# Two float32r halves for the stick-breaking triangle and ones products, and one page copy in three on VectorE

## The chip, the cores and the metric

The kernel runs on one core of a Trainium2 chip. The metric is device time in microseconds, the median of several executions of the whole program. The core's engines each run their own instruction queue in order and meet at semaphores: TensorE (PE in the rows; PEld is its weight load), VectorE (DVE), ScalarE (ACT), GpSimd (POOL) and SyncE (SP), which here only issues DMAs. TensorE writes only to PSUM, which has eight banks of 512 float32 columns.

## The reference, cut to what matters

The program is one step of a decoder layer: input projection, windowed attention, stick-breaking attention, output projection, cross attention and an MLP. Only the stick-breaking attention (mixer B) is changed. For every head and 128-query block it computes

```
z = einsum('bqhd,bkhd->bhqk', q, k) * HEAD_DIM ** -0.5 + sb_bias
log_1mb = where(causal, log_sigmoid(-z), 0)                 # = -softplus(z)
suffix = cumsum(log_1mb, axis=keys, reverse=True) - log_1mb
a = where(causal, exp(log_sigmoid(z) + suffix), 0)
out = einsum('bhqk,bkhd->bqhd', a, v)
```

There are 8 heads, 1024 prompt tokens that attend to each other, and 8 samples of 8 new tokens, each over 2048 cached keys in 16 pages of 128 rows that a page table names.

## The kernel before

All weights and activations are float32. The large products of the projections and the MLP are already made of float32r halves: a value is rounded to float32r (the high half, H in the names) and the rest is kept as a second float32r tensor (the low half, L), and three products H*H, H*L, L*H replace one float32 product. In the stick-breaking stage all products are plain float32, which TensorE runs as two passes, so each shows as two MATMUL records.

The stage walks 48 steps, `t` = 0 to 47. A step is one pair of heads (`j`), one half of the queries (`c`, 512 columns) and one block of 128 keys (`b`, from the last causal block down to 0). Blocks on the diagonal need fewer query columns: the widths of twelve successive steps are 128, 256, 384, 512, 128, 256, 384, 512, 512, 512, 512, 512, on average 384. For each of the two heads (`e` = 0, 1), a step does this:

- `pair_scores` (PE, L1387): scores into a PSUM bank. There are two sets of banks, for even and odd `t`.
- `pair_clamp` (DVE, L2262): adds the bias, clamps at 30, result in SBUF.
- `pair_log` (ACT, L1799 and L1800): Exp, then Ln(1 + x), both heads in one instruction each.
- `pair_softplus` (DVE, L2276): softplus, into `spb`, which has two buffers.
- `pair_exponent` (PE, L1400 and L1406): adds to the scores, in PSUM, the product of a constant triangle `negtri` with softplus (the suffix sum within the key block), and of a constant matrix of minus ones, `negones`, with the running sum `Rp` over later key blocks. This is the cumulative sum of the reference.
- `pair_weigh` (ACT, L1810): Exp of the result, the attention weights.
- `pair_values` (PE, L1418): weights times values.
- `pair_running` (DVE, L2293 to L2298): adds softplus to the running sum for the next step.

TensorE is software-pipelined by one step: in step `t` it issues `pair_scores(t + 1)`, `pair_exponent(t)` and `pair_values(t - 1)`.

The samples' 128 cached pages ride along. Every three steps (a cycle; `r = t % 3`, `m = t // 3`) the stage takes eight pages. Each page of keys is turned by TensorE into one PSUM bank, `KB` (`turn_page`, L1430, four transposes), and copied from there to SBUF by `page_keys` (ACT, L1793); there is one such bank, so a turn waits for the copy of the page before. A step has up to three pages, called early, middle and late (`page_slots`): none, 0, 1 at r = 0; 2, 3, 4 at r = 1; 5, 6, 7 at r = 2. The other sample work is spread over the cycle: scores of the eight pages at r = 0 (L1452, then `sample_in` on DVE and a transposition on PE); at r = 1 clamp, log (`sample_log`, L1816 and L1817 on ACT), softplus (`sample_softplus`, L2328 on DVE), running sums (`sample_running`, L2339 and L2342 on DVE) and the triangle and ones products (`sample_exponent`, L1471 and L1473 on PE); at r = 2 the weights (`sample_weigh`, L1824 on ACT) and the values (L1493 on PE). In this stage the order of the work is that of the Python loops at the end of each engine's block.

GpSimd computes nothing in this stage: it has issued the loads of the stage's operands and of the first gates, and waits.

Of the kernel before, what the change touches and what calls it, by code (L numbers as in the profile page):

```python
# [15 lines left out]
P = 128  # L16
D = 1024
# [44 lines left out]
def hybrid_decoder_kernel(nc, ins, outs, scratch):  # L62
# [168 lines left out]
    with ExitStack() as ctx:  # L231
# [138 lines left out]
        spb = cut(RX, 1024, 2, 2, 512)  # L370
# [4 lines left out]
        aN = cut(RX, 8192, 512)  # L375
        SBX = 8 * TOK + TT * SBW
# [16 lines left out]
        def overlay(*parts):  # L393
# [3 lines left out]
            for name, start, *dims in parts:  # L397
                if start > at:
# [9 lines left out]
                                               ("wL", 25600, 2, 2048), ("hidH", 29696, 2, 2, TOK), ("hidL", 34048, 2, 2, TOK))  # L408
        hT = cut(PA, 8704, KT, TOK)
# [31 lines left out]
        s_mem = sem("memory_inputs_landed")  # L441
# [8 lines left out]
        s_cqw = sem("cross_query_weights_landed")  # L450
        s_cow = sem("cross_output_weights_landed")
        s_kml = sem("memory_keys_and_values_landed")
        s_cs = sem("cross_scores_ready")
        s_cr = sem("cross_maximum_read")
        s_cm = sem("cross_negated_maximum_ready")
        s_cp = sem("cross_probabilities_ready")
        s_cz = sem("cross_inverse_ready")
# [21 lines left out]
        s_tml = sem("sample_bias_landed")  # L479
# [19 lines left out]
        s_wlg = sem("denominator_logarithm_ready")  # L499
# [20 lines left out]
        s_pg = sem("page_numbers_landed")  # L520
# [8 lines left out]
        s_bsp = sem("pair_softplus_ready")  # L529
        s_bR = sem("pair_running_sum_ready")  # L530
# [116 lines left out]
        def _(sp):  # L647
# [26 lines left out]
            for n, (_, hf, kv, x, bs) in enumerate(chunks[0:NWC]):  # L674
# [11 lines left out]
                if n == 3:  # L686
                    sp.wait_ge(s_tmo, 16)
                    sp.dma_start(Ts, sample_bias).then_inc(s_tml, 16)

            sp.wait_ge(s_wo, 1)  # L690
            sp.wait_ge(s_pg, 16)
# [64 lines left out]
            sp.dma_start(wcq.rearrange("p (k n) -> p k n", k=KT), cols(w_cq, 0, GW)).then_inc(s_cqw, 16)  # L756
# [3 lines left out]
            sp.dma_start(kmT, key_rows.rearrange("c p m -> p c m")).then_inc(s_kml, 16)  # L760
            sp.dma_start(vmr, p_memv[0, 0].rearrange("(t p) h d -> p t (h d)", p=P)).then_inc(s_kml, 16)
            for n in range(NWC, len(chunks)):
                if n == NWC + 4:
                    mlp_weights(0)
                    mlp_weights(1)
                    sp.dma_start(wco, cols(w_co, 0, D, 2)).then_inc(s_cow, 16)
# [16 lines left out]
        def _(gp):  # L783
# [161 lines left out]
            for i in range(KT):  # L945
                if i >= 2:
                    gp.wait_ge(s_ml, i - 1)
                for j in range(2):
                    gp.dma_start(sg[:, i % 2, j, :], gate_rows[j, i]).then_inc(s_gl[i % 2], 16)
# [11 lines left out]
        def _(pe):  # L961
# [379 lines left out]
            def cross_project(j):  # L1341
                t = order_mlp[j]
                n = NEWK if t == TT - 1 else P
                if j == 0:
                    pe.wait_ge(s_cow, 16)
                else:
                    pe.wait_ge(s_coe, t + 1)
                    pe.wait_ge(s_xa, 2 * TT + j)
# [13 lines left out]
            def cross_attention():  # L1362
# [3 lines left out]
                pe.wait_ge(s_kml, 32)  # L1366
# [29 lines left out]
            def pair_exponent(t):  # L1396
                lo = lo_of(t)
                pe.wait_ge(s_bsp, t + 1)
                for e in range(2):
                    last = pe.matmul(zbank(t, e)[:, lo:512], negtri[:, :], spb[:, t % 2, e, lo:512], start=False,  # L1400
                                     stop=first_of(t), skip_group_check=True)
                if not first_of(t):
                    pe.wait_ge(s_bR, sum_no[t - 1] + 1)
                    at = lo_of(t - 1)
                    for e in range(2):
                        last = pe.matmul(zbank(t, e)[:, at:512], negones[:, :], Rp[:, place(t) % 2, e, at:512], start=False,  # L1406
                                         stop=True, skip_group_check=True)
# [56 lines left out]
            def sample_exponent(k):  # L1464

                pe.wait_ge(s_zsp, k + 1)
                if k == 0:
# [3 lines left out]
                pe.matmul(bank(ZS)[:, :], negtri[:, :], spS[:, :], start=False, stop=False, skip_group_check=True)  # L1471
                pe.wait_ge(s_zR, k)
                pe.matmul(bank(ZS)[:, :], negones[:, :], RS[:, 1:5, :].rearrange("p y n -> p (y n)"), start=False, stop=True,  # L1473
                          skip_group_check=True).then_inc(s_zx, 1)
# [31 lines left out]
            def stick_breaking():  # L1506
                pair_scores(0)
# [58 lines left out]
            pe.wait_ge(s_cqw, 16)  # L1566
# [994 lines left out]
```

## Time and profile before

| | us |
|---|---|
| median of 3 runs | 2541.44 (2536.69 to 2545.6) |
| the profiled execution | 2538.77 |
| its span, first to last instruction | 2536.9 |
| stick-breaking stage, first to last step | about 910 to 1344 of the span |

The profile page gives, for each group of instructions, a count, the busy time, the mean duration of one, and the idle time of the engine just before them with what ended it. A MATMUL's duration includes filling and draining the array, so two successive ones overlap; the pace of a stream is read from the distance between starts. The windows view gives the busy time of each engine in a stretch and the granted TensorE clock (PEclk, 1.00 is 2.4 GHz, 0.50 is 1.2 GHz).

### The profile page before, as it was taken

How to read it: one execution, taken by the hardware profiler on the slowest of the kernel's cores; microseconds unless marked ns; L12 is line 12 of the kernel's file. 1: busy time of each engine (PE TensorE's matmuls, PEld its weight loads, DVE VectorE, ACT ScalarE, POOL GpSimd, SP SyncE). 2: the span in 40 equal slices, each digit the busy share in tenths (PEclk: the TensorE clock that was granted, in tenths of full speed). 3: DMA queues.
4: the chain of work that ended last, by engine and by line, in shares of the span. 5: the costliest groups of instructions: out<-in, count | busy, mean ns of one | idle time of the engine just before them, and what ended most of it. 6: DMA issues, size and time to landing. Idle time of an engine off the chain costs nothing.

```text
span 2536.9 us, 32586 instructions
## 1 busy us (share of the span) xinstructions
PE 2265.7 (89%) x13604; PEld 1837.5 (72%) x13604; DVE 903.5 (36%) x1270; ACT 649.1 (26%) x1016; POOL 101.8 (4%) x188
## 2 busy tenths in 40 slices
PE   6899999999676579898989987788999999999998
PEld 5899999999545444444445665457888988888897
DVE  5301011121116434454454322173344334334435
ACT  4211111111221145455451012152111111111112
POOL 2300010010200000000000000000000000000000
PEclk9999999999987679999999998799999999999999
DMA  6577762111660444554553401301111111111111
GB/s 208 188 259 263 236 230 69 50 51 46 255 231 1 179 122 145 160 160 147 153 156 126 162 17 40 109 1 42 34 35 50 50 34 50 51 34 34 50 34 71
DMA packets 146132, 274.61 MB, mean 108 GB/s; under 512 B 10921, under 2 KB 83394, under 8 KB 145218
## 3 DMA queue, kind: packets, MB, share of 16 engines
q1 hardware_dynamic: 129874, 181.50, 22.4%
q10 hardware_dynamic: 2656, 46.80, 5.5%
q0 software_dynamic: 13456, 44.23, 4.9%
q8 instruction: 108, 1.77, 0.3%
q14 instruction: 38, 0.31, 0.0%
HBM read 244.72 MB, written 73.77 MB: 126 GB/s over the span
## 4 chain that ended last, share of the span: by engine, by line
PE 76%; DVE 9%; ACT 7%; DMA 4%; issue 3%; POOL 1%; PEldq 0%; PEld 0%; ACTq 0%; SPq 0%; DVEq 0%
PE psum L1599 12%; PE psum L998 11%; PE psum L1002 11%; PE psum L1000 11%; PE psum L979 4%; PE psum L1430 2%; PE psum L1387 2%; PE psum L1493 1%; PE psum L1287 1%; PE psum L1288 1%; PE psum L1286 1%; PE psum L1252 1%; PE psum L989 1%; PE psum L1352 1%; PE psum L1452 1%
## 5 line engine op out<-in xcount | busy, mean ns | idle before, releaser
L998 PE MATMUL psum<-h0H,w0H 128*128 128x368 f32 (+1 forms) x1080 | 238.9, 330 | 0.0
L1002 PE MATMUL psum<-h0H,w0L 128*128 128x368 f32 (+1 forms) x1080 | 237.1, 328 | 0.0
L1000 PE MATMUL psum<-h0L,w0H 128*128 128x368 f32 (+1 forms) x1080 | 237.0, 328 | 0.0
L2521 DVE TENSOR_TENSOR xt<-psum,xt 128x1024 f32<-128x1024 f32 x144 | 174.6, 1221 | 138.4 <-PE psum L1599 138.4
L1599 PE MATMUL psum<-wH,hidH 128*128 128x512 f32 (+1 forms) x576 | 179.6, 393 | 11.4 <-DVE xt L2521 11.4
L1002 PEld LDWEIGHTS psum<-h0H,w0L 128*128 128x128 f32 x1080 | 185.6, 188 | 0.0
L1000 PEld LDWEIGHTS psum<-h0L,w0H 128*128 128x128 f32 x1080 | 185.6, 188 | 0.0
L998 PEld LDWEIGHTS psum<-h0H,w0H 128*128 128x128 f32 x1080 | 184.5, 188 | 0.1
L1599 PE MATMUL psum<-wH,hidL 128*128 128x512 f32 (+1 forms) x576 | 177.7, 390 | 0.0
L1599 PE MATMUL psum<-wL,hidH 128*128 128x512 f32 (+1 forms) x576 | 177.4, 389 | 0.0
L1000 PE MATMUL psum<-hTL,wH 128*128 128x368 f32 x744 | 163.3, 328 | 0.0
L1002 PE MATMUL psum<-hTH,wL 128*128 128x368 f32 x744 | 163.3, 328 | 0.0
L998 PE MATMUL psum<-hTH,wH 128*128 128x368 f32 x744 | 163.3, 328 | 0.0
L2160 DVE TENSOR_TENSOR w0L<-RA,w0H 128x1024 fp32r<-128x1024 f32 x46 | 56.3, 1224 | 276.1 <-ACT w0H L1650 276.0
L2512 DVE TENSOR_TENSOR PA<-PA 128x1088 f32<-128x1088 f32 x32 | 41.4, 1293 | 268.0 <-ACT PA L1945 268.0
L1887 ACT CAST wH<-PA 128x2048 fp32r<-128x2048 f32 x32 | 61.0, 1907 | 282.7 <-PE psum L1599 282.7
L1599 PEld LDWEIGHTS psum<-wH,hidH 128*128 128x128 f32 (+1 forms) x576 | 103.2, 182 | 40.7 <-DVE xt L2521 17.7
L998 PEld LDWEIGHTS psum<-hTH,wH 128*128 128x128 f32 x744 | 128.2, 188 | 2.0
L1000 PEld LDWEIGHTS psum<-hTL,wH 128*128 128x128 f32 x744 | 127.9, 188 | 0.0
L1002 PEld LDWEIGHTS psum<-hTH,wL 128*128 128x128 f32 x744 | 127.9, 188 | 0.0
L1599 PEld LDWEIGHTS psum<-wL,hidH 128*128 128x128 f32 (+1 forms) x576 | 104.7, 182 | 26.6
L1599 PEld LDWEIGHTS psum<-wH,hidL 128*128 128x128 f32 (+1 forms) x576 | 104.7, 182 | 26.0
(307 smaller groups left out, 3158.8 us busy)
## 6 DMA issues: line engine op xcount, KB each, us to landing
RA<-in_cache_sb_k SPq DMA_DIRECT2D x128, 256.0 KB, 2.9
RA<-in_cache_sb_v SPq DMA_DIRECT2D x128, 256.0 KB, 3.0
RA<-in_w_in SPq DMA_DIRECT2D x46, 512.0 KB, 5.9
PA<-in_w_up SPq DMA_DIRECT2D x16, 1024.0 KB, 5.1
PA<-in_w_down SPq DMA_DIRECT2D x16, 1024.0 KB, 4.9
out<-in_cache_win_k ACTq DMA_DIRECT2D x8, 2040.0 KB, 9.7
out<-in_cache_win_v ACTq DMA_DIRECT2D x8, 2040.0 KB, 15.2
RA<-in_cache_win_k SPq DMA_DIRECT2D x26, 512.0 KB, 7.6
```

Source lines behind the costliest of these rows:

```text
L979: last = pe.matmul(out, w, rhs[:, k, a:b], start=(k == 0), stop=(k == len(lhs) - 1))
L989: last = pe.matmul(out, w, rhs[:, k, a:b], start=(k == 0), stop=(k == len(lhs) - 1))
L998: pe.matmul(out, wh, rhs_high[:, k, a:b], start=(k == 0), stop=False)
L1000: pe.matmul(out, wh, rhs_low[:, k, a:b], start=False, stop=False)
L1002: last = pe.matmul(out, wl, rhs_high[:, k, a:b], start=False, stop=(k == len(high) - 1))
L1387: last = pe.matmul(zbank(t, e)[:, lo:512], kbT[HD * e:HD * (e + 1), j, b * P:(b + 1) * P], qbT[HD * e:HD * (e + 1), j, c * 512 + lo:(c + 1 ...
L1430: last = pe.transpose(bank(KB)[:, p * P:(p + 1) * P], kpg[:, n % KR, p * P:(p + 1) * P], ident[:, :])
L1599: last = pe.matmul(psum[0:n, at + 512 * b:at + 512 * b + 512], st[:, (c - 1) % 2, k, t * P:t * P + n], mv[:, k, 512 * b:512 * b + 512], st ...
L1887: nc.scalar.copy(wH[:, n % 2, :], raw[:, i % 2, :]).then_inc(s_wh, 1)
L2160: nc.vector.tensor_tensor(w0L[:, n % 2, :], w0[:, n % 2, :], w0H[:, n % 2, :].bitcast(F32), ALU.subtract).then_inc(s_wl, 1)
L2512: nc.vector.tensor_tensor(hid[:, :], hid[:, :], hid[:, :], ALU.mult).then_inc(s_hq, 1)
L2521: nc.vector.tensor_tensor(xt[0:n, t, :], psum[0:n, at:at + 1024], xt[0:n, t, :], ALU.add).then_inc(s_ev, 1)
```

## The change

Triangle and ones products (of the pairs, and of the samples from the second block on) become two float32r products each: constant times high half, then constant times low half. The constants `negtriR` and `negonesR` are float32r copies that GpSimd makes once before the stage. The halves come from:

- softplus of a pair: high half by a ScalarE copy, `pair_high`; low half by a VectorE subtraction, `pair_low`. `spb`, `spH` and `spL` have one buffer each;
- running sum of a pair: both halves on GpSimd, `running_split`;
- softplus and running sum of the samples: both halves on GpSimd, `sample_split`.

The Exp, Ln and the waits on them go by head instead of by pair. The late page's copy moves from ScalarE to the end of VectorE's step, `late_page_keys`. The second and later gate loads, issued by GpSimd, move from before the stage to behind its last split. Beside this, several semaphores are merged or replaced (page numbers with sample bias; memory inputs with cross attention's inputs, for which SyncE gets two waits; four short waits of ScalarE and VectorE on themselves use the engine's common counter).

```diff
@@ GpSimd, before and in the stage
-            for i in range(KT):
+            nc.gpsimd.tensor_copy(negtriR[:, :], negtri[:, :]).then_inc(s_ngr, 1)
+            nc.gpsimd.tensor_copy(negonesR[:, :], negones[:, :]).then_inc(s_ngr, 1)
+            def running_split(t):
+                k, lo, n = place(t), lo_of(t), sum_no[t]
+                b = (k + 1) % 2
+                gp.wait_ge(s_bR, n + 1)
+                if t >= 1:
+                    gp.wait_ge(s_bc, t)
+                nc.gpsimd.tensor_copy(RpH[:, b, :, lo:512], Rp[:, b, :, lo:512]).then_inc(s_bRw, 1)
+                gp.wait_ge(s_bRw, 2 * n + 1)
+                nc.gpsimd.tensor_tensor(RpL[:, b, :, lo:512], Rp[:, b, :, lo:512], RpH[:, b, :, lo:512].bitcast(F32),
+                                        ALU.subtract).then_inc(s_bRw, 1)
+            def sample_split(k):
+                gp.wait_ge(s_zsp, k + 1)
+                gp.wait_ge(s_zx, k)
+                nc.gpsimd.tensor_copy(spSH[:, :], spS[:, :]).then_inc(s_zw, 1)
+                gp.wait_ge(s_zw, 2 * k - 1)
+                nc.gpsimd.tensor_tensor(spSL[:, :], spS[:, :], spSH[:, :].bitcast(F32), ALU.subtract).then_inc(s_zw, 1)
+                gp.wait_ge(s_zR, k)
+                R = RS[:, 1:5, :].rearrange("p y n -> p (y n)")
+                nc.gpsimd.tensor_copy(RSH[:, :], R).then_inc(s_zRw, 1)
+                gp.wait_ge(s_zRw, 2 * k - 1)
+                nc.gpsimd.tensor_tensor(RSL[:, :], R, RSH[:, :].bitcast(F32), ALU.subtract).then_inc(s_zRw, 1)
+            for t in range(NP):
+                m, r = divmod(t, 3)
+                if t in sum_no:
+                    running_split(t)
+                if r == 1:
+                    sample_split(m + 1)
+            gp.wait_ge(s_bc, NP)
+            for i in range(1, KT):
...
@@ TensorE, pair_exponent and sample_exponent
-                pe.wait_ge(s_bsp, t + 1)
                 for e in range(2):
-                    last = pe.matmul(zbank(t, e)[:, lo:512], negtri[:, :], spb[:, t % 2, e, lo:512], start=False,
-                                     stop=first_of(t), skip_group_check=True)
+                    pe.wait_ge(s_bh, 2 * t + e + 1)
+                    pe.matmul(zbank(t, e)[:, lo:512], negtriR[:, :], spH[:, e, lo:512], start=False, stop=False,
+                              skip_group_check=True)
+                    pe.wait_ge(s_bw, 2 * t + e + 1)
+                    last = pe.matmul(zbank(t, e)[:, lo:512], negtriR[:, :], spL[:, e, lo:512], start=False, stop=first_of(t),
+                                     skip_group_check=True)
...
+                pe.wait_ge(s_zw, 2 * k)
+                pe.matmul(bank(ZS)[:, :], negtriR[:, :], spSH[:, :], start=False, stop=False, skip_group_check=True)
+                pe.matmul(bank(ZS)[:, :], negtriR[:, :], spSL[:, :], start=False, stop=False, skip_group_check=True)
+                pe.wait_ge(s_zRw, 2 * k)
...
@@ ScalarE
+            def pair_high(t):
+                lo = lo_of(t)
+                if t:
+                    act.wait_ge(s_bc, t)
+                for e in range(2):
+                    act.wait_ge(s_bsp, 2 * t + e + 1)
+                    nc.scalar.copy(spH[:, e, lo:512], spb[:, e, lo:512]).then_inc(s_bh, 1)
...
                 pair_weigh(t)
+                if t + 1 < NP:
+                    pair_high(t + 1)
                 if middle is not None:
                     page_keys(middle)
-                if late_ is not None:
-                    page_keys(late_)
@@ VectorE
+            def pair_low(t):
+                lo = lo_of(t)
+                if t:
+                    dve.wait_ge(s_bc, t)
+                for e in range(2):
+                    dve.wait_ge(s_bh, 2 * t + e + 1)
+                    nc.vector.tensor_tensor(spL[:, e, lo:512], spb[:, e, lo:512], spH[:, e, lo:512].bitcast(F32), ALU.subtract
+                                            ).then_inc(s_bw, 1)
+            def late_page_keys(n):
+                dve.wait_ge(s_bkt, n + 1)
+                if n >= 8:
+                    dve.wait_ge(s_zq, n // 8)
+                nc.vector.tensor_copy(ktp[:, n % 8, :], bank(KB)[:, :]).then_inc(s_bktv, 1)
...
                 pair_running(t)
+                pair_low(t)
                 if t >= 2:
                     pair_output(t - 2)
                 if t + 1 < NP:
...
                 if r == 1:
                     sample_softplus(m + 1)
                     sample_running(m)
+                if page_slots(t)[2] is not None:
+                    late_page_keys(page_slots(t)[2])
```

On ScalarE, this is a step with r = 1 in the wide part, from the step's log to the next step's, before the change (L1799, L1800 log; L1816, L1817 sample log; L1810 weights; L1793 page copies; `page_keys_turned` is TensorE's signal that a page stands in `KB`):

```order
L1799 ACTIVATE RA<-RA 128x1024 [waits pair_scores_clamped]
L1800 ACTIVATE RA<-RA 128x1024 [waits scalar_chain]
L1816 ACTIVATE RQ<-RQ 128x512 [waits sample_scores_clamped]
L1817 ACTIVATE RQ<-RQ 128x512 [waits scalar_chain]
L1810 ACTIVATE RA<-psum,sbb 128x512 [waits pair_values_added,pair_exponent_ready]
L1810 ACTIVATE RA<-psum,sbb 128x512
L1793 COPY RQ<-psum 128x512 [waits sample_scores_ready,page_keys_turned] x3
```

The same step after it (L1853, L1856 log; L1880, L1881 sample log; L1874 weights; L1864 the high half of the next step's softplus; L1846 page copies):

```order
L1853 ACTIVATE RA<-RA 128x512 [waits pair_scores_clamped] x2
L1856 ACTIVATE RA<-RA 128x512 [waits scalar_chain]
L1856 ACTIVATE RA<-RA 128x512
L1880 ACTIVATE RQ<-RQ 128x512 [waits sample_scores_clamped]
L1881 ACTIVATE RQ<-RQ 128x512 [waits scalar_chain]
L1874 ACTIVATE RA<-psum,sbb 128x512 [waits pair_values_added,pair_exponent_ready]
L1874 ACTIVATE RA<-psum,sbb 128x512
L1864 CAST spH<-RA 128x512 [waits pair_softplus_ready,pair_exponent_ready]
L1864 CAST spH<-RA 128x512 [waits pair_softplus_ready]
L1846 COPY RQ<-psum 128x512 [waits sample_scores_ready,page_keys_turned] x2
```

Of the three page copies in a row (middle, late, and the next step's early one) the late one has left, and the middle one now stands behind the two high halves.

On VectorE, after the change, the end of the same step and the beginning of the next (L2405 sample softplus; L2416, L2419 sample running sums; L2356 the late page; L2375 running sum; L2349 low halves; L2327 clamp):

```order
L2405 TENSOR_TENSOR RQ<-psum,RQ 128x512 [waits sample_running_sum_ready,sample_exponent_ready,sample_log_ready]
L2416 COPY RQ<-RQ 128x128 [waits sample_running_sum_ready]
L2419 TENSOR_TENSOR RQ<-RQ 128x128 [waits sample_softplus_ready,vector_chain]
L2419 TENSOR_TENSOR RQ<-RQ 128x128 [waits vector_chain] x3
L2356 COPY RQ<-psum 128x512 [waits sample_scores_ready,page_keys_turned]
L2375 TENSOR_TENSOR RA<-RA 128x1024 [waits pair_running_sum_split,pair_running_sum_ready,pair_softplus_ready]
L2349 TENSOR_TENSOR spL<-RA,spH 128x512 [waits pair_softplus_high_ready,pair_exponent_ready]
L2349 TENSOR_TENSOR spL<-RA,spH 128x512 [waits pair_softplus_high_ready]
L2327 TENSOR_SCALAR RA<-psum,sbb 128x512 [waits pair_softplus_ready,pair_scores_ready]
L2327 TENSOR_SCALAR RA<-psum,sbb 128x512
```

The rows L2356 and L2349 are new; before, the sample's last sum was followed at once by the running sum and the next clamp. The running sum, the low halves and the next step's clamp now all stand behind the wait for the late page.

On TensorE, after the change, the end of a step with r = 1 (L1468 values of the step before; L1522 to L1526 the samples' triangle and ones products, where one row each of L1471 and L1473 stood; L1480 the late page's turn; L1432 the scores of the next step but one; this stretch stands where these scores are 128 wide):

```order
L1468 MATMUL psum<-RA,RQ 64x512 [waits pair_weights_ready]
L1468 MATMUL psum<-RA,RQ 64x512
L1522 MATMUL psum<-spSH,negtriR 128x512 [waits sample_softplus_split,sample_softplus_ready]
L1523 MATMUL psum<-spSL,negtriR 128x512
L1525 MATMUL psum<-RSH,negonesR 128x512 [waits sample_running_sum_split]
L1526 MATMUL psum<-RSL,negonesR 128x512
L1480 MATMUL psum<-ident,RA 128x128 [waits page_keys_in_sbuf,k_page_landed0]
L1480 MATMUL psum<-ident,RA 128x128 x3
L1432 MATMUL psum<-RQ 128x128 [waits pair_weights_ready]
```

The late page's turn keeps its place behind the samples' products, and these now wait for GpSimd's splits.

## Rows read from the trace of the kernel before

**Rows 1.** Page head, then the windows view: stretch, busy us by engine, PEclk, DMA.
```profile
span 2536.9 us, 32586 instructions
...
920.00:1344.00 424.00, 376.64 (x2691) 197.56 (x2691) 195.19 (x391) 211.17 (x344) 0.00 (x0) 0.96 0.50 148
```

**Rows 2.** Source-line view, triangle and ones products: duration ns min/median/max, first and last start.
```profile
L1400 PE MATMUL psum<-RA,negtri x192: 275/592/697, 910.5 to 1335.7; 128*128 128x512 f32 x96, 128*128 128x128 f32 x32, 128*128 128x256 f32 x32, 128*128 128x384 f32 x32
...
L1406 PE MATMUL psum<-RA,negones x160: 272/486/593, 915.3 to 1337.4; 128*128 128x512 f32 x64, 128*128 128x128 f32 x32, 128*128 128x256 f32 x32, 128*128 128x384 f32 x32
...
L1473 PE MATMUL psum<-RQ,negones x32: 592/697/1222, 920.8 to 1333.9; 128*128 128x512 f32 x32
```

**Rows 3.** Waits, stretch 888 to 1344: total us, times, longest us.
```profile
ACT RQ L1793 <- PE psum L1430: 110.8, 82, 4.2
...
PE psum L1471 <- DVE RQ L2328: 20.3, 16, 2.3
```

**Rows 4.** Timeline, TensorE's pace: start us, us, engine, line, operation.
```profile
1119.05 0.19 PEld L1400 LDWEIGHTS psum<-RA,negtri 128*128 128x128 f32 x1 [0.24 <-issue]
...
1119.48 0.19 PEld L1400 LDWEIGHTS psum<-RA,negtri 128*128 128x128 f32 x1 [0.24 <-issue]
...
1500.81 0.39 PE L1287 MATMUL psum<-woL,mgH 128*128 128x512 f32 x1
1501.04 0.39 PE L1288 MATMUL psum<-woH,mgL 128*128 128x512 f32 x1
```

**Rows 5.** Groups by form, 888 to 1344: count, busy us, mean ns of one, idle before.
```profile
L1793 ACT COPY RQ<-psum 128x512 f32<-128x512 f32 x128 | 75.0, 586 | 110.8 <-PE psum L1430 110.8
...
L2342 DVE TENSOR_TENSOR RQ<-RQ 128x128 f32<-128x128 f32 x64 | 18.7, 292 | 2.2
...
L1817 ACT ACTIVATE RQ<-RQ 128x512 f32<-128x512 f32 x16 | 10.1, 630 | 0.5
...
L2262 DVE TENSOR_SCALAR RA<-psum,sbb 128x384 f32<-128x384 f32 x16 | 9.1, 612 | 11.8 <-PE psum L1392 11.8
...
L1810 ACT ACTIVATE RA<-psum,sbb 128x384 f32<-128x384 f32 x16 | 8.4, 578 | 2.5 <-PE psum L1406 2.5
...
L2306 DVE COPY RO<-psum 128x512 f32<-128x512 f32 x8 | 5.5, 683 | 0.6 <-PE psum L1418 0.6
...
L2298 DVE TENSOR_TENSOR RA<-RA 128x768 f32<-128x768 f32 x4 | 3.8, 951 | 0.0
...
L2298 DVE TENSOR_TENSOR RA<-RA 128x256 f32<-128x256 f32 x8 | 3.3, 417 | 0.0
...
L1799 ACT ACTIVATE RA<-RA 128x256 f32<-128x256 f32 x7 | 2.9, 418 | 16.0 <-DVE RA L2262 16.0
```

**Rows 6.** Timeline, 1124 to 1133: a copy, a turn between, and PE's r = 2 work.
```profile
1124.69 1.95 PE L1493 MATMUL psum<-RA 128*32 128x128 f32 x64
1124.80 0.59 ACT L1793 COPY RQ<-psum 128x512 f32<-128x512 f32 x1 [0.81 <-PE psum L1430]
...
1127.43 1.92 PE L1452 MATMUL psum<-RQ,qbb 128*32 128x512 f32 x16
...
1132.39 0.92 PE L1387 MATMUL psum<-RQ 64*128 64x384 f32 x4
```

**Rows 7.** Groups by form, whole span, of ScalarE's casts to float32r.
```profile
L1887 ACT CAST wH<-PA 128x2048 fp32r<-128x2048 f32 x32 | 61.0, 1907 | 282.7 <-PE psum L1599 282.7
...
L1856 ACT CAST woH<-PA 128x1024 fp32r<-128x1024 f32 x8 | 8.2, 1042 | 56.1 <-PE psum L1288 51.2 <-DMA PA<-in_w_out 4.9
```

**Rows 8.** Groups by form, whole span, of GpSimd's computing instructions.
```profile
L839 POOL TENSOR_SCALAR_AFFINE_SELECT newmask<-newmask 64x128 f32<-64x128 f32 x4 | 2.7, 680 | 0.6
...
L920 POOL MEMSET RA<- 128x512 f32 x1 | 0.6, 576 | 0.0
```

**Rows 9.** Windows view, around a wait for the samples' sums: PEclk before DMA share.
```profile
1031.00:1034.00 3.00, 3.00 (x8) 1.51 (x9) 0.36 (x1) 0.42 (x1) 0.00 (x0) 0.50 0.82 234
1028.00:1031.00 3.00, 1.51 (x3) 0.68 (x4) 2.79 (x10) 1.34 (x4) 0.00 (x0) 0.82 0.77 225
```

More of the change, by code:

```diff
@@ L1795, in pair_log @@
             def pair_log(t):
-                z = zb[:, :, lo_of(t):512]
-                act.wait_ge(s_bz, t + 1)
-                link(nc.scalar.activation(z, z, ACT.Exp))
-                nc.scalar.activation(z, z, ACT.Ln, bias=1.0).then_inc(s_bl, 1)
+                lo = lo_of(t)
+                for e in range(2):
+                    act.wait_ge(s_bz, 2 * t + e + 1)
+                    last = nc.scalar.activation(zb[:, e, lo:512], zb[:, e, lo:512], ACT.Exp)
+                link(last)
+                for e in range(2):
+                    nc.scalar.activation(zb[:, e, lo:512], zb[:, e, lo:512], ACT.Ln, bias=1.0).then_inc(s_bl, 1)
+            def pair_high(t):
+                lo = lo_of(t)
+                if t:
+                    act.wait_ge(s_bc, t)
+                for e in range(2):
+                    act.wait_ge(s_bsp, 2 * t + e + 1)
+                    nc.scalar.copy(spH[:, e, lo:512], spb[:, e, lo:512]).then_inc(s_bh, 1)
             def pair_weigh(t):
@@ L1827, in _ @@
             sample_log(0)
+            pair_high(0)
             for n in range(4):
@@ L2268, in pair_softplus @@
                 lo = lo_of(t)
-                dve.wait_ge(s_bl, t + 1)
-                if t >= 2:
-                    dve.wait_ge(s_bc, t - 1)
-                    done = [sum_no[x] for x in range(t - 1) if x in sum_no]
+                if t:
+                    dve.wait_ge(s_bw, 2 * t)
+                    done = [sum_no[x] for x in range(t) if x in sum_no]
                     dve.wait_ge(s_bR, done[-1] + 1)
@@ L2275, in pair_softplus @@
                     h = 2 * j + e
-                    last = nc.vector.scalar_tensor_tensor(out=spb[:, t % 2, e, lo:512], in0=zbank(t, e)[:, lo:512],
-                                                          scalar=sbb[:, h:h + 1], in1=zb[:, e, lo:512], op0=ALU.add,
-                                                          op1=ALU.max)
-                last.then_inc(s_bsp, 1)
+                    dve.wait_ge(s_bl, 2 * t + e + 1)
+                    nc.vector.scalar_tensor_tensor(out=spb[:, e, lo:512], in0=zbank(t, e)[:, lo:512], scalar=sbb[:, h:h + 1],
+                                                   in1=zb[:, e, lo:512], op0=ALU.add, op1=ALU.max).then_inc(s_bsp, 1)
+            def pair_low(t):
+                lo = lo_of(t)
+                if t:
+                    dve.wait_ge(s_bc, t)
+                for e in range(2):
+                    dve.wait_ge(s_bh, 2 * t + e + 1)
[6 more added lines that the diff above has]
+                nc.vector.tensor_copy(ktp[:, n % 8, :], bank(KB)[:, :]).then_inc(s_bktv, 1)
             def pair_running(t):
```

103 lines of the change are left out of this document (56 added, 47 removed).

## The prediction

> **What bounds the kernel now.** First the window of the stage: TensorE is busy for 377 of 424 us, VectorE for 195, ScalarE for 211, GpSimd not at all [rows 1]. Then the first and last start of the samples' ones product: 16 cycles of three steps from 920.8 to 1333.9, so 413 / 15 = 27.5 us a cycle [rows 2]. Then the waits: the largest are ScalarE's for page turns (111 us), which cost nothing while TensorE has work; TensorE's own is the wait at r = 1 for the samples' softplus, 20 us in 16 times [rows 3]. So the stage is TensorE's, but for a short chain through VectorE and ScalarE at r = 1.
>
> **What the change removes.** The line views count 192, 160 and 32 records of triangle, pair ones and sample ones products, and as many sample triangles as sample ones; two records make a float32 product [rows 2]. Weighted by their widths this is 81,920 columns, or 160 products of 512 columns. A float32 pass of 512 columns starts 0.43 us after the one before (1119.05 to 1119.48), a float32r product 0.23 us after (1500.81 to 1501.04) [rows 4]. Each product thus falls from two passes, 0.86, to two halves, 0.46: 160 x 0.40 = 64 us less work for TensorE, 4 us a cycle. If TensorE stayed the bound, a cycle would take 23.5 us. Float32r products of 128 and 256 columns are not in the trace; if two halves cost there what one float32 product did, the gain on 12,288 columns, 24 of the 160, would be missing: 10 us. Neither end enters the sum below, as TensorE is no longer the bound there.
>
> **What it adds: one chain through all engines.** In the orders after the change, ScalarE's copy of the middle page stands behind the high halves of the next softplus. TensorE turns the late page only when that copy has freed the bank. VectorE copies the late page ahead of the running sum and of the low halves, and behind these stands the next clamp, from which the next log, weights and high halves come. That closes a ring around one step, with only one step in it at a time. I take the mean width, 384, and count from the end of one step's low halves.
>
> - Clamp of the first head 0.61 [rows 5]. Then four Exp and Ln on ScalarE, each the mean of 0.42 at 256 and 0.63 at 512 columns, 0.52 [rows 5]: with an allowance of 0.04 at each handoff the last Ln ends at 2.85.
> - Two weights of 0.58, to 4.0 [rows 5]. Two high halves: a cast to float32r takes 1.04 for 1024 columns and 1.91 for 2048, so 0.85 a thousand, 0.50 for 384 [rows 7]: to 5.0. The softplus runs on VectorE under the second Ln and the weights.
> - Middle page copy 0.59 to 5.6 [rows 5]; 0.81 from the end of one copy to the start of the next, which is the turn [rows 6]: 6.4. Late copy, as any 512-column copy from PSUM on VectorE, 0.68 [rows 5]: 7.1.
> - Running sum 0.95 for two heads of 384 [rows 5], in 40 of 48 steps, 0.8: 7.9. Two low halves, between 0.42 at 256 and 0.95 at 768 columns of two SBUF operands, 0.55 each [rows 5]: 9.0.
>
> A step with r = 0 thus takes 9.0 us. At r = 2 the sample weights, 0.6, stand in ScalarE's queue: 9.6. TensorE's values and page scores (1.95 and 1.92) with the 384-wide scores (0.92) [rows 6] then lie between the late turn and the next triangle: the next clamp waits some 0.4 and the next weights 0.5, together 0.9.
>
> At r = 1 the chain goes through GpSimd. Sample log 2 x 0.63 behind the pair's, to 4.1 [rows 5], sample softplus 0.7, to 4.8. GpSimd then makes two casts and two subtractions of 512 columns in a row, and TensorE stands in the samples' products until the last of them, with the late turn behind. A GpSimd pass over 512 columns that only writes took 0.58 and a 128-column select 0.68 [rows 8]. A cast reads and writes, so I take 0.65; a subtraction has two operands, and between 0.58 and 4 x 0.68 = 2.7 I take twice the write, 1.15, nearer to the row of the same width. So 4.8 + 2 x (0.65 + 1.15) + handoffs = 8.55; the last two products 0.6, late turn 0.6, late copy 0.7, running sum 0.8, low halves 1.1: 12.4. Behind a wait of this kind TensorE ran at a granted 0.50, against 0.96 over the stage [rows 1, 9]. At that clock, the 1.2 GHz level, the products and the turn behind the wait take some 0.85 longer: 13.25.
>
> One more price is not in this trace, as GpSimd is idle in the stage: GpSimd and VectorE now read SBUF at the same moment. The samples' softplus releases GpSimd's cast and VectorE's sums together, and the running sum releases GpSimd's split and VectorE's low halves together. Below, it costs nothing. Above, each VectorE instruction that meets one of GpSimd's waits it out: at r = 1 the sums lose one subtraction and some 0.15 (1.3), and in each step with a running sum one low half loses a cast of 768 columns (0.8, so 2.0 a cycle). I take the first, where GpSimd starts while five VectorE instructions are still to come, and not the second, where VectorE's instruction is the next in its own queue: 1.3 a cycle, between 0 and 3.3.
>
> The Trainium skill says on this ("SBUF — State Buffer", who interferes with whom) that a VectorE instruction with two SBUF inputs and a GpSimd instruction that reads SBUF exclude each other for a whole instruction, the first to issue going first. No run here shows it yet; by that rule the upper end, 3.3, would be nearer. The skill ("GPSIMD Engine Reference", elementwise cycle accounting) has 4.5 us for a float32 add of 2048 columns on GpSimd; an estimate from it is 1.1 to 1.2 for 512, and the sum by it would be the same.
>
> **The sum.** 9.0 + 13.25 + 9.6 + 0.9 + 1.3 = 34.0 us a cycle against 27.5, so 6.5 x 16 = 104 us more, and about 1 for the first high half ahead of the first page copies. TensorE needs 23.5 of the 34 and hides its 64 us gain in waits. Against the profiled execution, 2538.8: 2643.8. The median of the runs is 2.7 above that execution, so I forecast **2646 us**.
>
> Costed at nothing: the constants' two copies, under the stage's last load; the later gate loads, issued after the last pair product but needed only behind the first gate's TensorE work; SyncE's new waits, for loads that landed long before or that nothing needs for tens of us; the merged semaphores, since the waits stay where they were. Should the gates be late, some 5 us are lost once.
>
> **The rivals.**
> - Heavier ring: the exclusion takes its full price (2.0 more), a subtraction on GpSimd costs 1.9 (1.5 more at r = 1), and at the lower clock the three turns and the boundary work stretch (1.5 more). Up to 5.0 x 16 = 80 us: about 2725. For it: GpSimd's rate and the low clock behind waits [rows 8, 9]. Against it: most of TensorE's work is off the ring.
> - Not slower: TensorE stays the bound, because the ring has slack that I do not see, and takes its 64 us: 2541 - 64 = 2477. It decides as soon as a cycle of the ring drops below 27.5 us, and holds fully below 23.5. For it: TensorE was busy in 377 of 424 us [rows 1]. Against it: even with fast subtractions (0.65: 1.0 off), no exclusion and full clock, the ring stays at 30.8.
> - Ring as forecast but light: subtractions at 0.65, no exclusion, full clock: 30.8, so 53 us more: 2595.
> - The halves do not gain what they should, since narrow float32r products are slow: 10 us more TensorE work than that, off the ring, hence the forecast's time.
>
> **How the numbers follow.** Forecast, with the slow-halves rival in it, 0.48; light ring 0.17; heavy ring 0.23; not slower 0.12, a quarter of it within 0.3%, which is about what this measurement can tell from no change. So slower 0.88, same 0.03, faster 0.09. The range that leaves out two in ten runs from just under the light ring, 2585, to 2735, just over the heavy one.
>
> **What would show it.** After the change the samples' ones products (now two lines) should start 33 to 35 us apart; TensorE's largest waits should be for GpSimd at r = 1 and for ScalarE's page copy; VectorE should wait for page turns in front of L2356; TensorE's busy time in the stage should fall by some 50 us or more at full clock. GpSimd's 512-column subtraction should take about 1.15 us, and a low half or a sum next to GpSimd's work should be longer than 0.55 or 0.29 if the two engines exclude each other. The forecast is wrong if cycles take 27 us or less, or if the waits lie outside this stage.

## The result, and the profile after

The changed kernel takes 2666.77 us (median of 4 runs, 2665.32 to 2669.03), the kernel before 2539.51 in the same session (4 runs). The ratio is 1.0499, with a 95% interval of 1.0477 to 1.0520: 127 us slower, where 2646 was forecast, within 2585 to 2735.

First the source-line view of one of the samples' ones products (duration ns min/median/max, first and last start), which answers to the last row of [rows 2]:

```profile
L1525 PE MATMUL psum<-RSH,negonesR x16: 793/793/797, 927.9 to 1456.2; 128*128 128x512 f32 x16
```

(1456.2 - 927.9) / 15 = 35.2 us a cycle of three steps, where it was 27.5. 7.7 x 16 = 123 us: nearly all of the loss lies in this stage.

The windows view (stretch, busy us by engine in the order PE, PEld, DVE, ACT, POOL, PEclk, DMA share and GB/s) answers to [rows 1] and [rows 9]. The first row is the whole stage, the second lies just behind a split of the samples' sums, the third in a step without one:

```profile
888.00:1480.00 592.00, 413.00 (x2866) 247.85 (x2866) 327.99 (x558) 251.44 (x514) 177.93 (x146) 0.81 0.40 119
...
1138.60:1142.60 4.00, 4.00 (x13) 1.87 (x12) 2.39 (x4) 0.00 (x0) 0.50 (x1) 0.50 0.15 39
1122.00:1126.00 4.00, 2.86 (x17) 1.58 (x16) 1.69 (x4) 1.54 (x5) 0.00 (x0) 1.00 0.62 175
```

TensorE stood idle for 179 of 592 us. No engine is full: the stage now goes at the pace of a chain. Which chain, the waits say (stretch 888 to 1480; total us, times, longest), against [rows 3]:

```profile
ACT RQ L1846 <- PE psum L1480: 169.4, 37, 9.2
DVE RQ L2356 <- PE psum L1480: 146.7, 45, 4.2
...
PE psum L1522 <- POOL spSL L972: 73.1, 16, 5.6
PE psum L1480 <- ACT RQ L1846: 63.2, 37, 4.2
...
PE psum L1525 <- POOL RSL L977: 28.7, 16, 2.3
```

TensorE's three large waits are for GpSimd, twice in each of the 16 cycles (102 us), and for ScalarE's page copies, mostly the middle one (63). VectorE waits 147 us for the late turn, with the running sum, the low halves and the clamp behind it. The timeline (start us, us, engine, line, operation, idle before and its releaser) shows the chain once round, through a step with r = 1, whose heads are 512 wide:

```profile
1128.06 1.40 DVE L2327 TENSOR_SCALAR RA<-psum,sbb 128x512 f32<-128x512 f32 x2
...
1132.51 0.69 DVE L2405 TENSOR_TENSOR RQ<-psum,RQ 128x512 f32<-128x512 f32 x1 [0.20 <-ACT RQ L1881]
...
1133.27 0.61 POOL L970 CAST spSH<-RQ 128x512 fp32r<-128x512 f32 x1 [2.90 <-DVE RQ L2405]
1133.37 2.65 DVE L2419 TENSOR_TENSOR RQ<-RQ 128x128 f32<-128x128 f32 x4
...
1133.96 1.27 POOL L972 TENSOR_TENSOR spSL<-RQ,spSH 128x512 fp32r<-128x512 f32 x1
...
1136.09 0.61 POOL L975 CAST RSH<-RQ 128x512 fp32r<-128x512 f32 x1 [0.86 <-DVE RQ L2419]
1136.78 1.26 POOL L977 TENSOR_TENSOR RSL<-RQ,RSH 128x512 fp32r<-128x512 f32 x1
...
1138.10 0.79 PE L1525 MATMUL psum<-RSH,negonesR 128*128 128x512 f32 x1 [1.53 <-POOL RSL L977]
...
1139.12 1.05 PE L1480 MATMUL psum<-ident,RA 128*128 128x128 f32 x4
...
1140.21 0.69 DVE L2356 COPY RQ<-psum 128x512 f32<-128x512 f32 x1 [4.18 <-PE psum L1480]
1140.82 1.22 DVE L2375 TENSOR_TENSOR RA<-RA 128x1024 f32<-128x1024 f32 x1
...
1141.95 2.13 DVE L2349 TENSOR_TENSOR spL<-RA,spH 128x512 fp32r<-128x512 f32 x2
...
1144.00 1.40 DVE L2327 TENSOR_SCALAR RA<-psum,sbb 128x512 f32<-128x512 f32 x2
```

From clamp to clamp this is 15.9 us; the ScalarE rows between 1128.8 and 1132.5 are left out. VectorE's sums (L2419) and GpSimd's first split meet from 1133.3 on, and GpSimd's second split waits for the sums. The samples' chain through GpSimd holds the late turn up to 1139.1, and everything on VectorE waits for the late page.

The groups by form (888 to 1480; count, busy us, mean ns of one, idle before) hold the prices that no trace of before had:

```profile
L2349 DVE TENSOR_TENSOR spL<-RA,spH 128x512 fp32r<-128x512 f32 x48 | 46.7, 1014 | 0.2 <-ACT spH L1864 0.2
L964 POOL TENSOR_TENSOR RpL<-RA,RpH 128x1024 fp32r<-128x1024 f32 x16 | 43.3, 2709 | 1.3
L2419 DVE TENSOR_TENSOR RQ<-RQ 128x128 f32<-128x128 f32 x64 | 39.6, 618 | 2.2
...
L977 POOL TENSOR_TENSOR RSL<-RQ,RSH 128x512 fp32r<-128x512 f32 x16 | 20.5, 1281 | 1.3
...
L970 POOL CAST spSH<-RQ 128x512 fp32r<-128x512 f32 x16 | 9.7, 609 | 54.6 <-DVE RQ L2405 54.6
...
L1853 ACT ACTIVATE RA<-RA 128x384 f32<-128x384 f32 x16 | 8.4, 523 | 5.4 <-DVE RA L2327 4.9
L1864 ACT CAST spH<-RA 128x384 fp32r<-128x384 f32 x16 | 7.4, 517 | 0.0
```

The samples' sums, 292 ns each in [rows 5], take 618 beside GpSimd, and 292 again in e3 below, which leaves the samples' splits out.

### The profile page after: what moved, and what is told of

The parts are those of the page before. It is cut to its first block, busy times and chain, and to the rows that moved or that the text cites. A ratio compares the mean times of both kernels' runs of the same rounds, so it can differ in the third digit from the quotient of the medians.

```text
span 2663.6 us, 33187 instructions
## 1 busy us (share of the span) xinstructions
PE 2264.5 (85%) x13604; PEld 1866.7 (70%) x13604; DVE 1023.9 (38%) x1411; ACT 675.4 (25%) x1163; POOL 278.8 (10%) x334
## 4 chain that ended last, share of the span: by engine, by line
PE 71%; DVE 12%; ACT 8%; issue 4%; DMA 3%; POOL 2%; PEldq 0%; PEld 0%; SPq 0%; ACTq 0%; DVEq 0%; POOLq 0%
PE psum L1653 12%; PE psum L1043 11%; PE psum L1047 11%; PE psum L1045 11%; PE psum L1024 4%; PE psum L1480 2%; PE psum L1546 2%; DVE RQ L2419 2%; PE psum L1331 1%; DVE spL L2349 1%; PE psum L1333 1%; PE psum L1332 1%; PE psum L1297 1%; PE psum L1034 1%; PE psum L1397 1%
## 5 line engine op out<-in xcount | busy, mean ns | idle before, releaser
L1480 PE MATMUL psum<-ident,RA 128*128 128x128 f32 x512 | 98.8, 326 | 63.4 <-ACT RQ L1846 63.2
L1480 PEld LDWEIGHTS psum<-ident,RA 128*128 128x128 f32 x512 | 71.1, 168 | 97.9 <-issue 94.3
```

The source lines that it names most:

```text
L1480: last = pe.transpose(bank(KB)[:, p * P:(p + 1) * P], kpg[:, n % KR, p * P:(p + 1) * P], ident[:, :])
```

## The experiments

Each was timed in three rounds beside the kernel before, and the ratio is to that; its median lay between 2540 and 2543 us. e1, e2 and e5 to e8 also carry one more wait on VectorE, for GpSimd's last split where a new running sum starts, which keeps the buffer safe in the new order. The table puts the steps of a cycle side by side: us from the first clamp of a step to that of the next, read from VectorE's timeline, mean of all steps from the fourth on. The column r = 1 is the stretch that holds the samples' products.

| kernel | r = 0 | r = 1 | r = 2 | cycle | time, us | ratio to before [95%] |
|---|---|---|---|---|---|---|
| before | 7.85 | 9.59 | 9.93 | 27.4 | 2539.51 | 1 |
| after | 9.41 | 14.67 | 11.06 | 35.1 | 2666.77 | 1.0499 [1.0477, 1.0520] |
| e1 late copy behind low halves | 8.16 | 14.53 | 11.37 | 34.1 | 2645.63 | 1.0419 [1.0393, 1.0445] |
| e2 late copy on ScalarE | 7.91 | 14.35 | 11.39 | 33.7 | 2633.19 | 1.0369 [1.0342, 1.0396] |
| e3 samples in float32 | 9.41 | 11.42 | 10.96 | 31.8 | 2605.34 | 1.0259 [1.0240, 1.0278] |
| e4 running split short | 8.68 | 14.23 | 11.15 | 34.1 | 2646.91 | 1.0424 [1.0406, 1.0442] |
| e5 = e1 + e3 | 8.16 | 9.86 | 11.26 | 29.3 | 2562.51 | 1.0086 [1.0069, 1.0102] |
| e6 middle copy first | 8.57 | 14.68 | 10.01 | 33.3 | 2638.10 | 1.0382 [1.0365, 1.0399] |
| e7 low halves first | 8.02 | 14.17 | 11.07 | 33.3 | 2636.64 | 1.0368 [1.0347, 1.0390] |
| e8 combined | 6.86 | 10.57 | 9.64 | 27.1 | 2528.07 | 0.9941 [0.9924, 0.9958] |

**e1: the late copy moved.** In the changed kernel, VectorE's late copy stands behind the low halves in place of ahead of the running sum:

```
-                if page_slots(t)[2] is not None:
-                    late_page_keys(page_slots(t)[2])
...
                 pair_running(t)
                 pair_low(t)
+                if t and page_slots(t - 1)[2] is not None:
+                    late_page_keys(page_slots(t - 1)[2])
```

> The late page's copy stays on VectorE, but stands behind the next step's running sum and low halves instead of ahead of them (a wait for the running sum's split at the start of a chain keeps the buffer safe). Ring theory: the turn, the late copy and the running sum leave the path from the high halves to the low halves, about 2.5 us a step at r = 0 and r = 2, and at r = 1 the step still ends with GpSimd's splits and the turn; a cycle of 27 to 30 us against 35.2, a time of 2540 to 2585 us. Rival, the samples' splits on GpSimd are the cause and the late copy's place is harmless: within 1% of 2667, at least 2640 us.

A miss of the theory: 2645.63, on the rival's side. At r = 0 the step did fall by 1.25 us; at r = 1 and 2 it did not. Two waits took the place of the one removed. The timeline of e1 through r = 1:

```profile
1121.15 2.65 DVE L2421 TENSOR_TENSOR RQ<-RQ 128x128 f32<-128x128 f32 x4
...
1123.72 1.22 DVE L2377 TENSOR_TENSOR RA<-RA 128x1024 f32<-128x1024 f32 x1
1123.87 1.54 POOL L975 CAST RSH<-RQ 128x512 fp32r<-128x512 f32 x1 [0.86 <-DVE RQ L2421]
...
1124.86 2.76 DVE L2349 TENSOR_TENSOR spL<-RA,spH 128x512 fp32r<-128x512 f32 x2
1125.49 1.58 POOL L977 TENSOR_TENSOR RSL<-RQ,RSH 128x512 fp32r<-128x512 f32 x1
...
1127.12 0.80 PE L1525 MATMUL psum<-RSH,negonesR 128*128 128x512 f32 x1 [2.79 <-POOL RSL L977]
...
1128.14 1.06 PE L1480 MATMUL psum<-ident,RA 128*128 128x128 f32 x4
...
1129.13 2.08 PE L1432 MATMUL psum<-RQ 64*128 64x512 f32 x4
...
1131.26 1.41 DVE L2327 TENSOR_SCALAR RA<-psum,sbb 128x512 f32<-128x512 f32 x2 [1.32 <-PE psum L1432]
```

The running sum and the low halves now start at once, and meet GpSimd's split of the samples' sums: its cast takes 1.54 in place of 0.61, its subtraction 1.58 in place of 1.26. And the clamp waits for its scores (L1432), which TensorE issues behind the samples' products and the late turn, at a granted clock of 0.50 (1127 to 1132), the lower level. The late turn delays the next clamp by two ways of nearly equal length, one through VectorE's queue, the other through TensorE's. At r = 0 and r = 1 my ring had only the first.

**e2: the late copy back on ScalarE,** behind the middle one, as before the change (its removal on VectorE is left out here):

```
                 if middle is not None:
                     page_keys(middle)
+                if late_ is not None:
+                    page_keys(late_)
```

> The late page's copy goes back to ScalarE, behind the middle one; all else as changed. Ring theory: low halves follow the high halves at once; ScalarE then waits out one turn (0.8) and copies (0.6) before the next log, so a step at r = 0 or 2 takes 6 to 7 us instead of 9 to 10, r = 1 about 12: a cycle of 26 to 29 us, 2525 to 2570 us. Rival, the samples' splits are the cause: at least 2640 us. Rival, ScalarE is so full that the copy costs there what it costs on VectorE: about 2667 us.

2633.19, between the theory's range and both rivals. It is a miss of the theory for the same reason: r = 0 falls by 1.5, r = 1 by 0.3, r = 2 not at all. In its waits the clamp's wait for the scores is now the largest of VectorE's:

```profile
DVE RA L2329 <- PE psum L1437: 110.7, 31, 14.3
```

It was 38.9 us in the changed kernel. The kernel before had it at 118 us too, but there TensorE was busy for 400 of the 456 us from 888 to 1344, and in e2 for 319: the scores come late without TensorE being full. Undoing the copy's move gives 34 us of the 127 back, not 100.

**e3: the samples' products in float32 again,** without GpSimd's split of them:

```
-                if r == 1:
-                    sample_split(m + 1)
...
-                pe.matmul(bank(ZS)[:, :], negonesR[:, :], RSH[:, :], start=False, stop=False, skip_group_check=True)
-                pe.matmul(bank(ZS)[:, :], negonesR[:, :], RSL[:, :], start=False, stop=True, skip_group_check=True
...
+                pe.matmul(bank(ZS)[:, :], negones[:, :], RS[:, 1:5, :].rearrange("p y n -> p (y n)"), start=False, stop=True,
...
```

> The samples' triangle and ones products go back to float32 and GpSimd's sample splits go away; the pairs and the late copy stay as changed. Ring theory: at r = 1 the path loses two casts and two subtractions (3.75) and the longer sums (1.3), and gets back one float32 product for two halves (0.4 each): about 3.5 to 4.5 us a cycle, 2595 to 2612 us. Rival, the samples' splits are the whole cause: 2550 us or less. Rival, the late copy's ring alone is the cause: over 2650 us.

2605.34, as expected: 61 us come back, nearly all at r = 1 (14.67 to 11.42, so 3.25 x 16 = 52). TensorE's work there got longer, and the kernel faster.

**e4: GpSimd's split of the running sum cut** to 8 columns a head. Only the cast is shown, the subtraction is cut likewise; the other columns of the halves stay zero, so this part of the result is left out.

```
-nc.gpsimd.tensor_copy(RpH[:, b, :, lo:512], Rp[:, b, :, lo:512])
+nc.gpsimd.tensor_copy(RpH[:, b, :, 504:512], Rp[:, b, :, 504:512])
...
```

> GpSimd's splits of the pairs' running sum work on 8 of the up to 512 columns of each head; the rest of the halves stays zero, so this part of the result is left out. All waits stay. If VectorE's low halves are long because they meet GpSimd's cast: they go back from 1.01 us to about 0.68 for 512 columns, some 0.7 us a step with a running sum, 2 us a cycle, 2630 to 2642 us. If the two engines do not exclude each other: the low halves stay at 1.01 and the time within 0.3% of 2667 us.

2646.91, 5 us above the range for low halves that meet the cast, and 20 below the changed kernel. The low halves at 512, by form, are back at 693 ns where they took 1014:

```profile
L2351 DVE TENSOR_TENSOR spL<-RA,spH 128x512 fp32r<-128x512 f32 x48 | 31.3, 693 | 0.2 <-ACT spH L1866 0.2
```

So the second meeting of GpSimd and VectorE costs 2 x 0.32 = 0.64 us in a pair of 512-wide low halves, on the mean of all steps, and 1.1 us a cycle in the end.

**e5: e1 and e3 together.**

> The late copy behind the low halves (as in the run that moved it alone, 2646) and the samples' products in float32 without GpSimd's sample splits (alone: 2605) together. Theory, two rings: once the late copy is off the path, the next clamp waits for the scores, which TensorE issues behind the late turn, and that waits at r = 1 for the samples' products; so the sample split decides there, and the two edits add more than their parts: 5 to 6 us a cycle below 2646, 2550 to 2575 us. If the two savings only add: 2605 - 21 = 2584. If they are the same waits: about 2605.

2562.51, as expected. Alone, e1 gave 21 us and e3 61; together 104. Without the samples' splits, the copy's move takes 1.56 us off that step (11.42 to 9.86), with it 0.14: each of the two waits had hidden the other's removal.

**e6: ScalarE copies the middle page ahead of the high halves.**

```
-                if t + 1 < NP:
-                    pair_high(t + 1)
                 if middle is not None:
                     page_keys(middle)
+                if t + 1 < NP:
+                    pair_high(t + 1)
```

> ScalarE copies the middle page before the two high halves instead of behind them; all else as changed (and the wait that keeps the running sum's buffer safe). If the middle copy's place behind the high halves is what makes the page bank late: about 1 us a step at r = 0 and 2, nothing at r = 1, where the turn waits for the samples' products: 2 us a cycle, 2625 to 2645 us. If the bank's turns are not on the path: within 0.5% of 2667.

2638.10, as expected: the late turn comes about one pair of high halves earlier, and r = 0 and r = 2 fall by 0.8 and 1.0. At r = 1 nothing changes, since the turn waits for GpSimd there.

**e7: VectorE's low halves and the next clamp ahead of the running sum.**

```
-                pair_running(t)
                 pair_low(t)
...
                     pair_clamp(t + 1)
+                pair_running(t)
```

> VectorE makes the low halves and the next clamp first, and the running sum behind them, in the time of ScalarE's Exp and Ln; so GpSimd's split of the running sum starts later and no longer beside the low halves. Theory: the running sum (0.8) and the meeting with GpSimd (0.75) leave the ring, 1.5 us a step, but at r = 1 GpSimd's sample splits start later behind the running sum's split: 3 us a cycle, 2590 to 2630 us; the low halves of 512 columns take about 0.68 again. If only the meeting counts: about 2637, as with the short split (2647) or a little less. If neither: 2660 or more.

2636.64: the figure named for the case that only the meeting counts, above the range of the theory. The timeline of e7 shows what was gained, in its first two rows, and what was lost, in the others:

```profile
1115.88 1.28 DVE L2349 TENSOR_TENSOR spL<-RA,spH 128x512 fp32r<-128x512 f32 x2
...
1120.74 2.35 POOL L964 TENSOR_TENSOR RpL<-RA,RpH 128x1024 fp32r<-128x1024 f32 x1
...
1121.55 0.69 DVE L2407 TENSOR_TENSOR RQ<-psum,RQ 128x512 f32<-128x512 f32 x1
1122.16 1.02 DVE L2418 COPY RQ<-RQ 128x128 f32<-128x128 f32 x1
...
1123.04 0.60 POOL L970 CAST spSH<-RQ 128x512 fp32r<-128x512 f32 x1
```

Apart from each other, the low pair takes 1.28 (2.13 together) and GpSimd's subtraction 2.35 (2.71). But the split, which starts later, runs into the samples' part: the samples' cast starts 0.8 us after their softplus, and VectorE's copy takes 1.02 in place of 0.22, up to the end of GpSimd's subtraction. r = 0 gains 1.4, r = 1 only 0.5, r = 2 nothing.

**e8: combined.** The samples in float32 (e3), all page copies on ScalarE (e2) with the middle one ahead of the high halves (e6), low halves and clamp ahead of the running sum (e7). The pairs keep their float32r halves.

> All together: the samples' products in float32, ScalarE copies all pages again with the middle one ahead of the high halves, VectorE makes low halves and clamp ahead of the running sum; the pairs' products stay in halves. Theory: the ring of a step falls to 7 us at r = 0 and 2 and to 9 to 10 at r = 1, a cycle of 25.5 to 27 us, near TensorE's own work of 24: 2510 to 2545 us, so no slower than the kernel before and up to 1% faster. If the halves of the pairs cost more than they bring in any order: above 2555 us.

2528.07, ratio 0.9941 [0.9924, 0.9958], as expected: 0.6% faster than the kernel before. It keeps the log by head, the single buffers and the merged semaphores of the change, so these do not explain the loss; none of them was run by itself. A windows row of e8 answers to the first row of this kind above:

```profile
888.00:1344.00 456.00, 373.75 (x2828) 216.22 (x2828) 254.80 (x508) 270.69 (x559) 100.59 (x82) 0.89 0.51 150
```

TensorE is busy for 374 of 456 us. The step with r = 1 still takes 1.0 more than before, r = 0 takes 1.0 less and r = 2 0.3 less. TensorE's work is shorter, but it stands idle for 82 us, against 56 in the kernel before in the same stretch: most of its gain still goes into waits.

**e9: the copy alone.** The kernel before with only the late page's copy moved to VectorE, at the same place as in the change.

> The kernel before, with only the late page's copy moved to VectorE, at the same place as in the change (ahead of the running sum and the next clamp); no halves. Theory: the move costs little by itself, because the ring through middle copy, late turn, late copy, running sum, clamp, Exp and Ln, weights is then some 2 us a step shorter than with the high and low halves, about 23 to 25 us a cycle against TensorE's 27.5: 2535 to 2570. Rival: the copy in VectorE's queue is a loss of its own, whatever stands with it: 2600 or more.

2553.80 against 2542.57, ratio 1.0044 [1.0031, 1.0058]: as expected, 11 us. Alone the move costs a third of what its undoing gives back in the changed kernel (34 us): it is harmful there by what else stands in the chain.

**e10: more work for TensorE.** In the changed kernel:

```
+                    for n in range(3):
+                        last = pe.matmul(zbank(t, e)[:, lo:512], negtriR[:, :], spL[:, e, lo:512], start=False,
+                                         stop=first_of(t) and n == 2, skip_group_check=True)
```

> The changed kernel, with each triangle product on a pair's low half issued three times in place of once (so the low halves of the softplus are added three times in the exponent). This is 192 more float32r products, of 0.23 us at 512 columns and about 0.18 on the mean: 35 us more work for TensorE. They run while the ones products would wait for GpSimd's split anyway. Theory, TensorE is no longer the bound: less than 12 us more than the changed kernel, 2660 to 2680. Rival, TensorE is still the bound or on the ring there: the full 35 us, about 2700.

2673.19, ratio 1.0511 [1.0484, 1.0539], whose interval overlaps that of the changed kernel. 35 us more TensorE work (an estimate from the pace at full clock) moved the median by 6 us, and the profiled executions differ by 11, mostly at r = 0 (9.41 to 10.09): TensorE is not the bound, though its work is not wholly free.

**e11: the order alone.** The kernel before with VectorE's clamp ahead of the running sum.

> The kernel before, with only VectorE's order turned: the next clamp ahead of the running sum, as in the combined kernel. Tells whether that kernel's 15 us came from this order or from the halves. If from the halves (TensorE is the bound before, and the order only moves slack): 2532 to 2545, within 0.3% of the kernel before. If from the order: 2520 to 2530.

Ratio 0.9994 [0.9977, 1.0010]: nothing. This order alone does not make e8 faster than the kernel before.

## Why the prediction came out right

**TensorE's gain was hidden.** Float32r products start 0.24, 0.18 and 0.12 us apart at 512, 384 and 256 columns, and some 0.11 at 128; timeline of the changed kernel, two of each kind in a row:

```profile
1120.28 0.28 PE L1454 MATMUL psum<-RpH,negonesR 128*128 128x256 f32 x1
...
1120.40 0.28 PE L1456 MATMUL psum<-RpL,negonesR 128*128 128x256 f32 x1
...
1128.53 0.34 PE L1454 MATMUL psum<-RpH,negonesR 128*128 128x384 f32 x1
...
1128.71 0.34 PE L1456 MATMUL psum<-RpL,negonesR 128*128 128x384 f32 x1
...
1144.48 0.40 PE L1454 MATMUL psum<-RpH,negonesR 128*128 128x512 f32 x1
...
1144.72 0.40 PE L1456 MATMUL psum<-RpL,negonesR 128*128 128x512 f32 x1
```

So the saving per product is there, and the rival of slow narrow halves falls. My test for it, 50 us less busy time in the stage, could not be read: TensorE was busy for 413 us, where it was 400 in 888 to 1344, and its mean clock there fell from 0.93 to 0.81. By e10, 35 us of its work were worth 6 to 11 us of the time.

**The chain, term by term.** Forecast 9.0 (r = 0), 14.55 (r = 1, with the 1.3 of the first exclusion) and 10.5 (r = 2, with the boundary); measured 9.41, 14.67 and 11.06. The prices I had from bounds came out close: GpSimd's cast 0.61 for 0.65, its subtraction 1.28 for 1.15, high half 0.52 for 0.50, Exp at 384 0.52 for 0.52. The first exclusion: four sums take 2.65 in place of 1.27 (in the kernel before and in e3), 1.4 for my 1.3. The clock: behind the split it is 0.50, the lower level, and the two products and the turn last from 1138.10 to 1140.17, 2.07 us. By the 1.2 that I had for them they are 0.87 longer, by the pace of this trace at full clock (2 x 0.24 + 0.60) 1.0, for my 0.85.

**What was mis-sized.** The step "not the second, where VectorE's instruction is the next in its own queue" was wrong. Both engines are released by the running sum and do meet: a pair of 512-wide low halves takes 2.13 for 1.28 alone (e7), which is the 0.8 that I had priced and left out. Three rows show how they meet: the cast, from the timeline; the two low halves beside it, from the source-line view of 1141 to 1145 (duration ns min/median/max, first and last start); the cast apart from low halves, by form in e7:

```profile
1142.10 1.43 POOL L962 CAST RpH<-RA 128x1024 fp32r<-128x1024 f32 x1 [4.05 <-DVE RA L2375]
...
L2349 DVE TENSOR_TENSOR spL<-RA,spH x2: 684/1104/1523, 1141.9 to 1142.6; 128x512 fp32r<-128x512 f32 x2
...
L962 POOL CAST RpH<-RA 128x1024 fp32r<-128x1024 f32 x16 | 16.6, 1039 | 101.8 <-DVE RA L2377 101.8
```

The Trainium skill ("SBUF — State Buffer", who interferes with whom) has the two engines exclude each other for a whole instruction, the first to issue going first. The trace agrees: the first low half, begun ahead of the cast, takes 0.68 as ever; the cast, begun within it, takes 1.43 for 1.04; the second low half, begun within the cast, takes 1.52 and ends 0.54 us after it; the subtraction, begun within that, takes 2.71 for 2.35 (means by form). Each waits out what is left of the other's instruction.

Taken in full, 2.0 a cycle, the second meeting would have overshot: e4 shows that 1.1 of it reaches the end. With it the cycle is 34.0 + 1.1 = 35.1, but that this fits so well is in part luck. By step the forecast was 0.41, 0.12 and 0.56 short (r = 0, 1, 2), while e4 takes 0.73 and 0.44 off the first two and nothing off r = 2. So at r = 0 and r = 1 other terms were some 0.3 too high, and no run tells which. At r = 2 something else was short. The samples' values, 1.95 in [rows 6], took over 3 us in 11 of 16 cycles (in 4 before):

```profile
1151.12 3.54 PE L1546 MATMUL psum<-RA 128*32 128x128 f32 x64
...
1155.77 1.41 DVE L2327 TENSOR_SCALAR RA<-psum,sbb 128x512 f32<-128x512 f32 x2 [0.67 <-PE psum L1432]
```

Here the granted clock was 0.58 (1150.50 to 1154.60), near the lower level, after TensorE had waited 3.52 us for ScalarE's middle copy, and the clamp behind waited 0.67 for my 0.4. I had put this stretch at the lower clock into the heavy rival alone. No experiment isolates it.

**What the prediction did not show.** It took the way through VectorE's late copy for the one chain, and counted the way late turn, scores, clamp at r = 2 alone, as the boundary of 0.9. e1 and e2 show that this second way is of nearly the same length. The trace of the kernel before had signs of it in its waits (888 to 1344): the largest of all was the clamp's for the scores, and TensorE's largest was not the 20 us for the samples' softplus that the prediction names, but one for page copies:

```profile
DVE RA L2262 <- PE psum L1392: 117.9, 31, 14.5
...
PE psum L1430 <- ACT RQ L1793: 27.1, 26, 2.2
```

Both ways have the high halves, the middle copy and the late turn in common, and at r = 1 GpSimd's splits. So the sum held, but an engineer who had used it to choose the cure would have moved the late copy first and got 21 or 34 of 127 us. What remains open is how the 34 us of e2 and the 61 of e3 share the rest: the steps of the table don't add up, since each fix exposes the next wait.

## What to carry to other kernels

A product made cheaper by splitting its operand is paid for on the engines that split. Count the split on the chain from one step to the next, not on the engine that gains, and put on the critical step only what a fast engine splits. Before a queue is reordered, follow a blocked resource (here the one bank of page turns) through every queue that stands behind it: two ways of equal length need both to be cut. Two engines that get in each other's way are cheapest apart in time, but the work that is put off meets something else.

## What the runs showed of the hardware

- GpSimd's cast of 128x1024 to float32r took 1.04 us and its subtraction 2.35 us apart from VectorE's low halves (e7), 1.41 and 2.71 beside them.
- VectorE's sums of 128 columns were more than twice as long (0.62 for 0.29) beside GpSimd. The first of the four at 1133.37 took 0.65 and ended 0.14 us after GpSimd's cast, the second took 1.31 and ended 0.14 us after its subtraction, the last two took 0.29 each. The samples' subtraction took 1.27 beside these sums, and 1.58 in e1 beside running sum and low halves.
- In e7 VectorE's softplus, with one operand in PSUM, took its usual 0.69 us within GpSimd's subtraction; the copy from SBUF to SBUF behind it took 1.02 in place of 0.22.
- TensorE's wait for GpSimd at r = 1 is paid twice: the turn behind it took 1.05 us (0.60 to 0.66 in the steps around it), and the four 512-wide score products 2.08 (1.13 in the steps around it), at a granted clock of 0.50, the lower level.
